# Attention moved between projections: keys and values in two passes over x, and one plan that all engines follow

## The edit

The kernel's order is replaced by one list of steps, PLAN, that each engine walks, taking the steps that concern it. A tick of it holds one projection unit (keys of a pair and group, values of a tile, or a slab) and its taking out of one of three banks.

- First pass over x: keys of pairs 0 and 1, values of heads 0 to 3, with the slabs q and ag between groups. Second pass, x loaded and split again: the other keys and values. Then the late slabs, and five begun output slabs.
- The attention of a pair is 11 slots, one per tick, from ticks 4, 15, 29 and 40 of what follows the first pass. In a slot with two score blocks, one is put ahead of the tick's unit and the other behind it.
- Score blocks are 2 tiles of keys by 256, 224, ... 32 queries (4 tiles by 256, 192, 128, 64 before). ScalarE reads the first head of each block and VectorE the second. Sums of exponentials are spread by a product with ones, with no transpose.
- Mean squares of x come from rows of tokens (a further load) with ScalarE's Square and accumulation; before, ScalarE squared channels, VectorE added and TensorE summed.
- The gain goes into the weights. The first x and keys weights come in quarters.
- Slabs cc and cx have 288 columns (400 before). The sample stream's attention uses plain float32 products, without splitting the cache. The gates pg and cg use Tanh on ScalarE and a product on VectorE.

```diff
-BQ = NOWN // NBLK
-BW = [NOWN - BQ * b for b in range(NBLK)]
-BOFF = [BT * sum(BW[:b]) for b in range(NBLK)]
-TW = BT * sum(BW)
...
-WEIGHTS = ([("q", p) for p in range(4)] + [(n, j) for j in range(2) for n in ("pu", "pg")]
-           + [("ag", p) for p in range(4)]
-           + [(n, j) for j in range(2) for n in ("cc", "cx", "cb", "cg")])
-SLABS = WEIGHTS[:12] + [("ck", p) for p in range(4)] + WEIGHTS[12:16] + [("cv", i) for i in range(4)] + WEIGHTS[16:]
-CACHED = ("ck", "cv")
...
-PAIR_STEPS = [
-    ("turn", 0), ("scores", 1, 0, 0), ("spread", 0), ("out_begun", 0), ("scores", 1, 0, 1), ("shift", 0, 0),
-    ("exp", 0, 0), ("block_max", 1, 0), ("shift", 0, 1), ("exp", 0, 1), ("scores", 1, 1, 0), ("out_begun", 1),
-    ("shift", 0, 2), ("exp", 0, 2), ("sum", 0, 0), ("outputs", 0, 0), ("scores", 1, 1, 1), ("shift", 0, 3),
-    ("exp", 0, 3), ("sum", 0, 1), ("block_max", 1, 1), ("out_begun", 2), ("outputs", 0, 1), ("scores", 1, 2, 0),
-    ("sum", 0, 2), ("outputs", 0, 2), ("scores", 1, 2, 1), ("sum", 0, 3), ("sums", 0), ("outputs", 0, 3),
-    ("block_max", 1, 2), ("out_begun", 3), ("scores", 1, 3, 0), ("inverse", 0), ("sums_spread", 0), ("out_begun", 4),
-    ("scores", 1, 3, 1), ("rescale", 0), ("mix", 0), ("block_max", 1, 3), ("maxima", 1), ("mix_split", 0),
-]
...
+TQ = [NOWN - OWN * g for g in range(NG)]
+TOFF = [4 * sum(TQ[:g]) for g in range(NG)]
+TW = 4 * sum(TQ)
+EXPS = ((0,), (1,), (2, 3), (4, 5, 6, 7))
+EARLY_SLABS = [("q", p) for p in range(4)] + [("ag", p) for p in range(4)]
+LATE_SLABS = [("pu", 0), ("pu", 1), ("pg", 0), ("cc", 0), ("pg", 1), ("cx", 0), ("cb", 0), ("cg", 0), ("cc", 1), ("cx", 1),
+              ("cb", 1), ("cg", 1)]
+OUT_SLABS = [("y", m) for m in range(D // P)]
+SLABS = EARLY_SLABS + LATE_SLABS + OUT_SLABS
+NE_S, NL_S, NOUT = len(EARLY_SLABS), len(LATE_SLABS), len(OUT_SLABS)
...
+SLAB_WIDTH = {"pu": NE, "cc": CS, "cx": CS}
...
+def key_ticks(h, g):
+    n = NG * h + g
+    p, q = 2 * h, 2 * h + 1
+    units = [("keys", g, p), ("keys", g, q)] + [("values", h, g, i) for i in tiles_of(g)]
+    ticks = [[("unit", u), ("take", u)] for u in units]
+    ticks[1][1:1] = [("key_sums", g, p)]
+    ticks[2][1:1] = [("key_sums", g, q), ("key_rstd", h, g)]
+    if n + 1 < 2 * NG:
+        ticks[0] += [("x_split", n + 1, 0)]
+        ticks[1] += [("x_split", n + 1, 1)]
+        if n:
+            ticks[0][0:0] = [("x_load", n + 1)]
+    if h == 0 and g + 1 < NG:
+        ticks[2] += [("rows", i) for i in tiles_of(g + 1)] + [("token_rstd", g + 1)]
+        if g + 2 < NG:
+            ticks[2] += [("rows_load", i) for i in tiles_of(g + 2)]
+    return ticks
...
+def first_phase():
+    ticks = [key_ticks(0, g) for g in range(NG)]
+    ticks[1][0] += [("e_load", 0)]
+    ticks[2][0] += [("e_squares", 0)]
+    ticks[2][1] += [("e_rstd", 0), ("slab_load", 0)]
+    ticks[2][2] += [("slab_load", 1)]
+    ticks[2].append([("unit", ("spread_e",)), ("take", ("spread_e",))])
+    ticks[3][0] += [("e_split", 0)]
+    ticks[3][1] += [("e_split", 1)]
+    ticks[3].append(slab_tick("q", 0) + [("slab_load", 2), ("q_squares", 0)])
+    ticks[3].append(slab_tick("q", 1) + [("slab_load", 3), ("q_sums", 0), ("q_squares", 1)])
+    ticks[4][0] += [("q_sums", 1)]
...
+def pair_slots(p):
+    def fill(*groups):
+        return [(what, p, g) for g in groups for what in ("scores", "score_out")]
+    def block(what, *groups):
+        return [(what, p, g) for g in groups]
+    def exps(*batches):
+        return [s for b in batches for s in block("shift", *EXPS[b]) + [("exp", p, b)]]
+    return [
+        fill(0, 1),
+        fill(2, 3) + block("block_max", 1),
+        fill(4, 5) + block("block_max", 2, 3),
+        fill(6, 7) + block("block_max", 4, 5),
+        block("block_max", 6, 7) + [("maxima", p)],
+        [("turn", p)],
+        [("spread", p)] + exps(0, 1),
+        [("outputs", p, 0)] + exps(2, 3) + block("block_sum", 1),
+        [("outputs", p, 1), ("outputs", p, 2)] + block("block_sum", 2, 3, 4),
+        [("outputs", p, 3)] + block("block_sum", 5, 6, 7) + [("sums", p)],
+        [("sums_spread", p), ("mix", p)],
+    ]
...
+def second_phase():
+    ticks = [t for g in range(NG) for t in key_ticks(1, g)]
+    ticks[1] += [("forget", 0)]
+    ticks[5] += [("new_key_squares", 0)]
+    ticks[6] += [("new_key_sums", 0), ("own_out", 0)]
+    ticks[9] += [("unit", ("norm", 4)), ("take", ("norm", 4))]
+    ticks[10] += [("unit", ("norm", 5)), ("take", ("norm", 5))]
+    ticks[20] += [("ck_load", 0)]
+    ticks[27] += [("cv_load", 0)]
+    ticks[30] += [("slab_load", NE_S), ("slab_load", NE_S + 1)]
+    return ticks
...
+def third_phase():
+    sample = [[("unit", ("ss", c)), ("take", ("ss", c))] for c in range(3)]
+    return [
+        [("slab_load", NE_S + 2), ("slab_load", NE_S + 3), ("gather", 1), ("cache_forget", 0)] + slab_tick("pu", 0),
+        [("pool_windows", 0)] + slab_tick("pu", 1) + [("slab_load", NE_S + 4)],
+        slab_tick("pg", 0) + [("slab_load", NE_S + 5), ("unit", ("norm", 6)), ("take", ("norm", 6)),
...
+    ] + [[("slab_split", NE_S + NL_S + m), ("begun", m)] for m in range(BEGUN)]
+FIRST_SLOT = (4, 15, 29, 40)
+EARLY_MIX = 43
+def plan():
+    first, rest = first_phase(), second_phase() + third_phase()
+    for p in range(PAIRS):
+        slots = pair_slots(p)
+        rest += [[] for _ in range(FIRST_SLOT[p] + len(slots) - len(rest))]
+        for i, slot in enumerate(slots):
+            head = 2 if slot[0][0] == "scores" else 0
+            rest[FIRST_SLOT[p] + i][0:0] = slot[:head]
+            rest[FIRST_SLOT[p] + i] += slot[head:]
+    rest[EARLY_MIX] += [("mixed_split", 4 + p) for p in range(PAIRS - 1)]
+    ticks = first + rest
+    for i in range(1, len(ticks)):
+        for step in [s for s in ticks[i] if s[0] == "slab_split"]:
+            ticks[i].remove(step)
+            ticks[i - 1].insert(0, step)
+    last = [("mixed_split", 4 + PAIRS - 1)]
+    for m in range(NOUT):
+        if m + BEGUN < NOUT:
+            last.append(("slab_split", NE_S + NL_S + BEGUN + m))
+        last += [("out", m), ("y", m)]
+    return [s for t in ticks for s in t] + last
+PLAN = plan()
+UNITS = [s[1] for s in PLAN if s[0] == "unit"]
+TAKES = [s[1] for s in PLAN if s[0] == "take"]
...
+            def square_rows(i):
+                n = nth_rows(i)
+                r, m = (n - 1) % ROW_RING, NQ if i == NT else P
+                act.wait_ge(rows_in[r], 16 * ((n - 1) // ROW_RING + 1))
+                act.activation(rows[r][0:m, :], rows[r][0:m, :], ACT.Square, accum_out=x_ss[0:m, i:i + 1]).then_inc(rows_sqd, 1)
...
```

More of the change, by code:

```diff
@@ L91 @@
[L91 to L97, removed]
-ARENA = 212320
[L102 to L119, removed]
@@ L122, in slab_before @@
[L122 to L131, removed]
+SLAB_COL = {"q": Q0, "ag": Q0 + 3 * DA, "pu": 0, "pg": DP, "cb": C0, "cc": C0 + DC, "cx": C0 + 2 * DC, "cg": C0 + 3 * DC}
+SLAB_WIDTH = {"pu": NE, "cc": CS, "cx": CS}
+MIX_ORDER = (0, 1, 6, 7, 2, 3, 4, 5)
+OUT_BANK = (2, 3, 4, 0, 1, 5, 2, 3)
@@ new lines, with tiles_of @@
+BEGUN = 5
+RING_BANKS = (2, 3, 4)
+SMALL_BANK, TURN_BANK, PV_BANK = 5, 6, 7
+ROW_RING = 3
+X0_PARTS = 4
+TAKEN_BY_DVE = ("spread_e", "norm", "pg", "cx", "cb", "cg", "pool", "ss", "so")
+ARENA = 212320
+def tiles_of(g):
+    return [2 * g, 2 * g + 1] + ([NT] if g == 0 else [])
+def key_ticks(h, g):
[15 more added lines that the diff above has]
+    return ticks
@@ new lines, with nth, unit_no, rows_before @@
+PLAN = plan()
+UNITS = [s[1] for s in PLAN if s[0] == "unit"]
+TAKES = [s[1] for s in PLAN if s[0] == "take"]
+def nth(what, *args):
+    return [s for s in PLAN if s[0] == what].index((what,) + args) + 1
+def unit_no(unit):
+    return UNITS.index(unit) + 1
+def rows_before(g):
+    return sum(len(tiles_of(n)) for n in range(g))
+def nth_rows(i):
+    return [n for g in range(NG) for n in tiles_of(g)].index(i) + 1
+def key_no(g, p):
+    return [u for u in UNITS if u[0] == "keys"].index(("keys", g, p)) + 1
@@ L134, with taken_by_dve, take_no @@
+def taken_by_dve(unit):
+    return unit[0] in TAKEN_BY_DVE
+def take_no(unit):
+    return [u for u in TAKES if taken_by_dve(u) == taken_by_dve(unit)].index(unit) + 1
 class Steps:
@@ L226, in encoder_layer @@
[L226 to L235, removed]
@@ L250, in encoder_layer @@
[L250 to L255, removed]
+        k_raw = at(KR, "k_raw", [P, PAIRS, SEQ])
+        v_raw = [at(o, f"v_raw{f}", [P, NT, VW[f]]) for f, o in enumerate((V0, V1))]
@@ new lines, in encoder_layer @@
+        vs_raw = [at(VS + 4 * VW[0] * f, f"vs_raw{f}", [NQ, VW[f]]) for f in range(2)]
+        e_raw = at(ER, "e_raw", [P, KT, NE])
+        e_lo = at(ER, "e_lo", [P, KT, NE], F32R)
+        e_hi = at(ER + 4 * KT * NE, "e_hi", [P, KT, NE], F32R)
+        e_rows = at(ER + 4 * KT * NE, "e_rows", [P, 3, D])
+        q_n = at(QN, "q_n", [P, PAIRS, OS])
+        ag = at(AG, "ag", [P, PAIRS, OS])
+        att_lo = at(AG, "att_lo", [P, PAIRS, OS], F32R)
+        att_hi = at(QN, "att_hi", [P, PAIRS, OS], F32R)
```

(258 more changed lines are left out.)

1906 lines of the change are left out of this document (795 added, 1111 removed).

## The computation

```python
h = rmsnorm(x, norm_g)                                   # D_MODEL = 1024
proj = jnp.einsum('btd,de->bte', h, w_in)
pu, pg, q, k, v, ag, fl, cb, cc, cx, cgate = jnp.split(proj, _split_points(), axis=-1)
a = pooling of pu (windows 2, 4, 8, 16), times pool_w, pool_scale and silu(pg)
q, k = rmsnorm(q), rmsnorm(k)                            # per head, 8 heads of 64
F = cumsum(log_sigmoid(fl + b_f))
s = q @ K.T * scale + F_q - F_k, masked to k_pos <= q_pos
b = softmax(s) @ V * silu(ag)
c = cb * conv3(cc * cx) * silu(cgate)
x_out = x + concat([a, b, c]) @ w_out
```

## Where the time went without the edit

| | |
|---|---|
| time, median of 3 runs | 513.31 us (512.5 to 546.62) |
| span of the profiled execution, slowest core | 509.8 us |
| spans of the eight cores | 499.7 to 509.8 us |
| mean granted TensorE clock, dies 0 and 1 | 0.912, 0.915 |
| busy: TensorE, VectorE, ScalarE, GpSimd | 432.2, 261.5, 209.8, 71.9 us |
| moved by DMA | 37.86 MB, 74 GB/s |

### Its profile

The page is one execution under the profiler, slowest core; times in us unless marked ns, Lnnn a source line. Parts: engine busy times, 40 slices in busy tenths (PEclk is TensorE's granted clock), DMA queues, the critical chain, the costliest instruction groups (busy, mean ns, idle before and its releaser), DMA issues.

```text
span 509.8 us, 9405 instructions; the slowest of 8 cores (499.7 to 509.8 us)
## 1 busy us (share of the span) xinstructions
PE 432.2 (85%) x3424; PEld 399.9 (78%) x3424; DVE 261.5 (51%) x455; ACT 209.8 (41%) x404; POOL 71.9 (14%) x85
## 2 busy tenths in 40 slices
PE   0699899999999999998999899797557584675987
PEld 0699899999999999998989889686436354454977
DVE  1926414171635141404538867454676576685752
ACT  5643351524642425224242534512365285282510
POOL 1000023111022020222338750000000000000000
PEclk9989999999999999999899989978568775685989
DMA  7930202020202020045343744702400200002002
GB/s 200 314 121 1 84 1 84 0 84 2 84 1 84 1 84 1 1 156 145 126 129 95 208 155 132 161 0 80 170 1 0 84 1 1 1 2 87 2 1 87
DMA packets 19804, 37.86 MB, mean 74 GB/s; under 512 B 4488, under 2 KB 13224, under 8 KB 19248
## 3 DMA queue, kind: packets, MB, share of 16 engines
q1 hardware_dynamic: 19760, 37.27, 23.8%
HBM read 34.99 MB, written 2.27 MB: 73 GB/s over the span
## 4 chain that ended last, share of the span: by engine, by line
PE 69%; DVE 14%; ACT 7%; issue 7%; DMA 2%; DVEq 1%; ACTq 0%; SPq 0%
PE banks L1236 19%; PE banks L1238 18%; PE banks L1237 18%; PE banks L1448 4%; PE banks L1291 2%; ACT t L878 2%; DVE t L1198 2%; PE banks L1283 2%; ACT t L859 1%; DVE slab_lo L951 1%; DMA slab_raw<-ws 1%; DVE m_b L1008 1%; PE banks L1498 1%; DVE s_acc L1009 1%; DVE s_acc L1008 1%
## 5 line engine op out<-in xcount | busy, mean ns | idle before, releaser
L1236 PE MATMUL banks<-x_hi,wk_hi 128*128 128x256 f32 (+1 forms) x256 | 75.8, 296 | 16.3 <-DVE wk_lo L936 16.3
L1236 PE MATMUL banks<-wv_hi,x_hi 128*128 128x260 f32 (+1 forms) x272 | 78.2, 287 | 0.0
L1238 PE MATMUL banks<-wv_hi,x_lo 128*128 128x260 f32 (+1 forms) x272 | 77.0, 283 | 0.0
L1237 PE MATMUL banks<-wv_lo,x_hi 128*128 128x260 f32 (+1 forms) x272 | 76.7, 282 | 0.0
L902 DVE TENSOR_REDUCE x_ss<-x_sq 128x256 f32<-128x1024 f32 (+1 forms) x15 | 29.5, 1970 | 86.5 <-ACT x_sq L715 86.5
L1238 PE MATMUL banks<-x_hi,wk_lo 128*128 128x256 f32 (+1 forms) x256 | 73.5, 287 | 0.0
L1237 PE MATMUL banks<-x_lo,wk_hi 128*128 128x256 f32 (+1 forms) x256 | 73.5, 287 | 0.0
L951 DVE TENSOR_TENSOR slab_lo<-slab_raw,slab_hi 128x1024 fp32r<-128x1024 f32 x36 | 44.2, 1244 | 37.5 <-ACT slab_hi L748 37.3
L878 ACT ACTIVATE t<-banks,neg_f,rk 128x192 f32<-128x192 f32 (+3 forms) x100 | 39.7, 478 | 56.5 <-PE banks L1450 56.5
L1236 PEld LDWEIGHTS banks<-x_hi,wk_hi 128*128 128x128 f32 x256 | 49.9, 195 | 16.3 <-issue 16.3
L1236 PE MATMUL banks<-e_hi,slab_hi 128*128 128x272 f32 (+1 forms) x160 | 53.4, 334 | 0.2 <-ACT ag L794 0.2
(11 more groups left out here) (234 smaller groups left out, 817.4 us busy)
## 6 DMA issues: line engine op xcount, KB each, us to landing
slab_raw<-ws SPq DMA_DIRECT2D x20, 512.0 KB, 4.6
x_raw<-xg SPq DMA_DIRECT2D x7, 1024.0 KB, 5.5
slab_raw<-wo SPq DMA_DIRECT2D x8, 512.0 KB, 4.2
wv_raw<-wv SPq DMA_DIRECT2D x2, 1040.0 KB, 13.7
wk_raw<-wk SPq DMA_DIRECT2D x4, 512.0 KB, 9.7
slab_raw<-ck SPq DMA_DIRECT2D x4, 512.0 KB, 4.0
slab_raw<-cv SPq DMA_DIRECT2D x4, 512.0 KB, 3.5
e_raw<-xe SPq DMA_DIRECT2D x1, 1600.0 KB, 8.8
```

Of the source, the lines that this page charges most:

```text
L1236: pe.matmul(out, hi, rhi, start=first, stop=False)
L1237: pe.matmul(out, hi, rlo, start=False, stop=False)
L1238: return pe.matmul(out, lo, rhi, start=False, stop=last)
```

## Measured

The kernel now needs 7.6% less time.

The kernel after takes 474.04 us against 513.58 us before: 39.5 us less, ratio 0.924 (95% interval 0.9204 to 0.9276). The forecast was 440 us with a range of 415 to 470: the direction held, the size didn't.

A forecast was written before the change was run, and what follows sets the result against it. TensorE fills most of the span but waits in attention for chains over VectorE and ScalarE. Sum: 513 - 36 - 18 - 7 - 8 - 6 - 6 + 16 = 448, taken as 440 us for slack in the chains, range 415 to 470.

The forecast's parts named there:

- 36 us of idle time: Attention stretch, 356 to 484 us: projection units between chain links bring back 36 of TensorE's 44 us idle.
- 18 us by the clock: Attention stretch: 84 us busy would take about 60 at full clock; 18 of these 24 us counted as gain.
- 7 us ahead of attention: Stretch of 300 to 356 us, TensorE idle for 7 at clock 0.88: gives 7 us.
- 8 us off the start: Start, where TensorE waits 16.3 us for the first low parts: loading and splitting in quarters gives 8 us.
- 12 for narrower slabs, key sums and score columns: Four slabs cut from 400 to 288 columns, 6 us; half the key sums and a tenth of score columns, 6 us.
- 16 of new waits and sample products: Losses added: 12 us for waits of in-order queues and 4 for the new sample products.
- 12 us for waits in in-order queues: In-order queues, where a score read or a shift holds up a take: 12 us lost.
- slack in the chains: Chains spread over 11 ticks leave several us of slack each: the sum of 448 us is taken as 440.
- Half of the key sums: Key sums: half of them go; with a tenth of the score columns, 6 us gained.
- the DMA share of 0.11: Second loading of x: fits in DMA that is busy 0.11 there.
- its heaviest load: Late slabs with two pairs of heads load VectorE most; VectorE and ScalarE both stay under 60% of the span.
- The rival: Some 50 attention ticks lose 2 us each to their slowest engine, projections' clock falls to 0.8: 535 us; slower has 0.07.

## Afterwards

### Why the prediction had the direction right and the size wrong

**What made the kernel faster.** The cause is that attention's chains run among projections. With all else of the change kept and attention put into ticks of its own, the kernel took 541.36 us against 474.04 us: 67.3 us by the medians, 65 by the ratios. Bare, attention took 135 us in which TensorE was busy 75.4 at a granted clock of 0.71; among projections it adds about 68 us. From 192 to 345 us, with two pairs of heads and the scores of a third among the projections, TensorE runs at 0.97 and is busy 145 of 153 us. The prediction said that units of 2.7 us between the links would bring back 36 us of idle time, 18 us by the clock and 7 us ahead of attention, 61 in all. The mechanism holds and the size roughly. That 67 lies so close to 61 is in part luck: the bare run lets the pairs follow each other without overlap and its attention is 7 us longer than the old one (135 against 128 us), so against the old order the placing is worth nearer 60 us, an estimate. The Trainium skill's Perfetto Trace Analysis (Optimization Strategy) says that interleaving regimes with different busiest engines may improve performance; bare attention has VectorE busy 101.7 of 135 us and projections have TensorE full, and the trace agrees.

**The step that failed.** The prediction summed all the rest to about nothing, 4 us of gain: 8 us off the start, 12 for narrower slabs, key sums and score columns, against 16 of new waits and sample products. Measured, the kernel with attention bare is 27.7 us slower than the one before (541.36 against 513.65 us; 26 by the ratio), at least 7 of them by its own pairs without overlap, so the rest costs some 20 us. The term that was mis-sized is the 12 us for waits in in-order queues: it was meant for score reads and shifts in the ticks with attention, and the first pass over x, which has no attention, was given no loss at all. That pass is where the time went: by 192 us the kernel after has done 1160 matmuls and the one before 1422, which is 31 us of work at 119 ns each (an estimate). There TensorE stood idle 36.3 us for 19.4 before, and its granted clock was 0.90 for 0.99.

Three smaller steps were off too. The terms of the prediction add up to 448 us; the last 8 us, down to 440, were taken for slack in the chains, and no run shows them. Half of the key sums were to go, and none did: 128 products before and after; what went are the 32 products that summed the squares of x, busy 4.0 us. And the DMA share of 0.11, by which the second loading of x was said to fit, was right for the second pass (0.27 from 192 to 345 us, TensorE full) but says nothing of the first, which now carries x, the rows of tokens, own rows and weights: 0.50 over the first 192 us, and 0.92 from 40 to 60 us.

**How it costs.** An x that has landed late doesn't stop its own user, which comes 12 us later; it stops ScalarE, whose next task stands behind the split, and so the keys that are finished. ScalarE waited 7.69 us for x at 54 us, then did 4 us of tasks that stood ahead of the keys (the split and three squares), and TensorE stood 7.19 us for the squares of keys. Putting the splits one unit later took 8.5 us off the time (465.55 us) and the wait for the squares from 16.7 to 5.8 us. Leaving out the loads of rows, with the squares taken of old rows, took 5.7 us off (468.35); the time from request to landing of x hardly moved (7.2 to 7.1 us), so the place of the waits matters more than the traffic. Both, with the values' weights ahead of the rows, took 14.2 us (459.8): within what the intervals tell, the first two add up. So 14 of the 27.7 us are shown to hang on late landings and the place of their waits. The other half stays open. At least 7 us of it are the bare pairs, as said. In the last run TensorE still waited 21.7 us for low parts of slabs, 15.4 of them in the first 192 us, and 9.4 us for the first weights; that the remaining loss is these waits is argued, not shown.

**The start.** The prediction gave 8 us for loading in quarters. TensorE did start at 10.5 us and not at 16.3, but stood again for 6.5 us with only the first two key units done. ScalarE had the squares of rows ahead of it, waited 1.79 us for the values' weights, which landed 11.7 us after their issue, and split all eight of them (3.35 us) before it took the keys:

```profile
21.27 3.35 ACT L818 ACTIVATE wv_hi<-wv_raw,g_in 128x264 fp32r<-128x264 f32 x8 [1.79 <-DMA wv_raw<-wv]
24.53 0.36 ACT L851 ACTIVATE k_raw<-banks 128x256 f32<-128x256 f32 x1
```

By 60 us TensorE had done 308 matmuls against 314. The gain was given back whole.

**VectorE in the late stage.** The prediction called this its heaviest load, and it was busy 36 of 40 us from 380 to 420 us. With 10.8 us of its work left out there the time fell by 3.5 us (470.49), which the intervals don't clear. Its time there is full, but by the medians it is mostly not what the stage waits for.

**The block ahead of the unit.** With both score blocks behind the projection the time was 474.48 us: no difference. The prediction took no gain from it, rightly.

**The rival.** That each tick would wait for its slowest engine and the clock fall to 0.8 in the projections did not come in the second pass, whose ticks hold attention (0.97 there). A weaker form of it came in the first pass, which has no attention (0.90), and among the late slabs: from 345 to 460 us TensorE was idle 18 of 115 us at 0.90, where the prediction left only 8 idle us of the old 51. No single wait there is over 3.2 us, and none of them was taken out by itself.

### What to carry to other kernels

In this kernel a chain over three engines was hidden by putting work of the full engine between its links. It was not free: among projections attention added 68 us, where its own TensorE work at full clock would be 54 (75.4 x 0.71, an estimate). When a plan adds loads, read the DMA share of the stage as it will be, not as it was. Above all look for the engine that waits for a landing while it owes another engine something. Put each wait for a landing behind all that is already due, as late as its user allows, and look again at what then stands behind it: here TensorE's wait for slabs grew from 14.4 to 21.8 us.

### What was not expected of the hardware

A long stall of TensorE cost more than its length here. After the wait of 6.50 us at 19 us, matmuls of 264 columns started 0.22 us apart for some 6 us and 0.12 us apart from 32.4 us on (the timeline below has lines of both: start, duration); so that stall took about 3 us more (an estimate) at the lower of the two clock levels. After the wait of 7.19 us that ended at 66.9 us they were again 0.22 us apart, up to 72.8 us. The Trainium skill's TensorE: Matmul & The Clock Gate (Wait — 56ns, not 53.3ns?) gives the spacing as columns over 1.2 GHz when throttled and over 2.4 GHz plus 2.5 ns otherwise, by its rule 220 and 112 ns here; the trace has 220 and about 122 ns, and the measurement stands.

```profile
25.37 0.99 PE L1426 MATMUL banks<-blk,k_sq 128*128 128x2 f32 x4 [6.50 <-ACT k_sq L856]
...
27.02 0.42 PE L1288 MATMUL banks<-wv_hi,x_hi 128*128 128x264 f32 x1
27.24 0.42 PE L1289 MATMUL banks<-wv_lo,x_hi 128*128 128x264 f32 x1
...
34.95 0.28 PE L1289 MATMUL banks<-wv_lo,x_hi 128*128 128x264 f32 x1
35.07 0.28 PE L1290 MATMUL banks<-wv_hi,x_lo 128*128 128x264 f32 x1
```

A reciprocal of 128x256 on VectorE, read from a bank, took 1.75 us, four times a product of the same size (0.43 us; 0.425 for the one that reads a bank), and stands at the end of every pair's chain:

```profile
L1271 DVE RECIPROCAL rec<-banks 128x256 f32<-128x256 f32 x4 | 7.0, 1751 | 1.0 <-PE banks L1513 1.0
L1272 DVE TENSOR_TENSOR scale_o<-rec,ag 128x256 f32<-128x256 f32 x4 | 1.7, 426 | 0.4
```
